# The first expert block gathers its rows by the id list, as the other blocks do

## The edit

Block 0 of each layer takes its rows from `x_hat` by the id list. The pick matmuls, the one-hot matrices and the high and low copies of the normalised rows are gone. Chunks 4 and 5 wait for the normalised rows instead of the picks. Each id now has a row of 64 int32 (256 B) to itself in `slot_ids`, and a scatter writes whole such rows. In layer 0 the three broadcast loads of the next norm (`norm_pool(pool, 2)`) are issued before the scatters instead of after them, once the logits are done.

```diff
+ID_ROW = 64
-        slot_ids = [... (Y_BLOCKS * P, 1), I32 ...]
+        slot_ids = [... (Y_BLOCKS * P, ID_ROW), I32 ...]
         def index_load(sp, layer):
             sp.wait_ge(id_put, 128 * (layer + 1))
-            sp.dma_start(IDX, slot_ids[layer].rearrange("(b p) o -> p (b o)", p=P),
+            sp.dma_start(IDX, slot_ids[layer][:, 0:1].rearrange("(b p) o -> p (b o)", p=P),
         def rows_gather(pool, layer, b, G, first=False):
-            hold(pool, xt_T, G + layer)
+            if not first:
+                hold(pool, xt_T, G + (-1))
         def first_load(sp, layer, c0, base):
                 if i == RING:
-                    sp.wait_ge(picked, 2 * layer + 2)
+                    sp.wait_ge(n_rows, TT * (4 if layer else 1) + 1)
+                if i == MOE_RING:
+                    index_load(sp, layer)
...
                 expert_chunk(sp, layer, ["gate", "up"][i // 4], i % 4, 0, i % MOE_RING, used)
-                if i == 5:
-                    index_load(sp, layer)
         def put_ids(pool, layer):
-                    in_=SLOTS[:, j:j + 1], in_offset=None,
+                    in_=SLOTS[:, j:j + ID_ROW], in_offset=None,
         def moe(layer, n0):                      # GpSimd
                 put_rows(pool, layer)
+                if layer == 0:
+                    hold(pool, lg_ps, TT)
+                    norm_pool(pool, 2)
                 put_ids(pool, layer)
-                if layer == 0:
-                    norm_pool(pool, 2)
                 hold(pool, idx_in, 16 * (layer + 1))
...
-                rows_gather(pool, layer, 1, base + 1)
+                rows_gather(pool, layer, 0, base + (layer + 1), first=(layer == 0))
+                hold(pool, xr_in, base * 16 + 16 * (layer + 1))
+                rows_gather(pool, layer, 1, base + (layer + 2))
             def moe(layer, n0):                  # TensorE
                 route_pe(pe, layer)
-                pe.wait_ge(routed, layer + 1)
-                pe.wait_ge(n_lo, TT * (2 if layer == 0 else 5))
-                pick_tokens(pe, layer, 0)
-                pick_tokens(pe, layer, 1)
-                pe.wait_ge(xr_done, layer * 2 + 2)
+                pe.wait_ge(xr_in, base * 16 + 16 * (layer + 1))
                 transpose_tokens(pe, base + layer)
             def moe(layer, n0, gate_count):      # VectorE
                 route_dve(dve, layer, o)
-                first_pick(dve, o)
                 route_rest_dve(dve, layer, o)
```

More of the change, by code:

```diff
@@ L78, in shape_constants @@
         decay[h] = np.where(rel >= 0, np.exp(rel * log_gamma[h]), 0.0) * RK ** -0.5
-    slots = np.zeros((P, 2 * TT + Y_BLOCKS), np.int32)
+    slots = np.full((P, 2 * ID_ROW + 2 * TT), NO_ROW, np.int32)
     slots[:, 0:2 * TT] = np.arange(2 * TT)[None, :] * P + np.arange(P)[:, None]
-    empty = np.full(Y_BLOCKS * P, NO_ROW, np.int32)
-    empty[::P] = SPARE_ROW
-    slots[:, 2 * TT:] = empty.reshape(P, Y_BLOCKS)
+    slots[0, ID_ROW + 2 * TT:] = SPARE_ROW
     return {"table": table, "rope": rope, "decay": decay.astype(np.float32), "slots": slots}
@@ L150, in build_trunk @@
         x_hat = [nc.dram_tensor(f"x_hat{i}", (2 * T + 1, D), F32, kind="Internal").ap() for i in range(2)]
-        slot_ids = [nc.dram_tensor(f"slot_ids{i}", (Y_BLOCKS * P, 1), I32, kind="Internal").ap() for i in range(2)]
+        slot_ids = [nc.dram_tensor(f"slot_ids{i}", (Y_BLOCKS * P, ID_ROW), I32, kind="Internal").ap() for i in range(2)]
         raw_arrived = [sem(f"raw_arrived{s}") for s in range(MOE_RING)]
@@ L542, in index_load, with rows_gather @@
             sp.wait_ge(id_put, 128 * (layer + 1))
-            sp.dma_start(IDX, slot_ids[layer].rearrange("(b p) o -> p (b o)", p=P),
+            sp.dma_start(IDX, slot_ids[layer][:, 0:1].rearrange("(b p) o -> p (b o)", p=P),
                          allow_slow_non_contiguous=True).then_inc(idx_in, 16)
-        def rows_gather(pool, layer, b, G):
+        def rows_gather(pool, layer, b, G, first=False):
             pool.tensor_copy(GATHER_IDX, IDX[:, ds(b, 1)]).then_inc(gather_idx_set, 1)
             hold(pool, gather_idx_set, G)
-            hold(pool, xt_T, G + layer)
+            if not first:
+                hold(pool, xt_T, G + (-1))
             pool.indirect_dma_start(
@@ L587, in by_pair @@
             return rows.rearrange("q (m p k) -> q m k p", p=P, k=2)
[L589 to L598, removed]
         def transpose_tokens(pe, g):
@@ L644, in first_pe @@
                 expert_mms(pe, c0 + 4 + m, m, XTH, XTL, UP_PS)
-            pe.wait_ge(xr_in, base * 16 + 16)
+            pe.wait_ge(xr_in, g * 16 + 32)
             transpose_tokens(pe, g + 1)
@@ L660, in expert_pe @@
             pe.wait_ge(hid_lo, B * 2)
-            pe.wait_ge(xr_in, B * 16 + 16)
+            pe.wait_ge(xr_in, g * 16 + 32)
             transpose_tokens(pe, g + 1)
@@ L690, in y_out_pool @@
             ).then_inc(y_store, 16)
[L692 to L695, removed]
         def tokens_hi(act, g):
@@ L838, in build_trunk @@
         IDX = sc(10820, Y_BLOCKS).bitcast(I32)
-        SLOTS = sc(10848, 2 * TT + Y_BLOCKS).bitcast(I32)
+        SLOTS = sc(10848, 2 * ID_ROW + 2 * TT).bitcast(I32)
+        NO_IDS = SLOTS[:, ID_ROW + 2 * TT:]
         GATHER_IDX, SCATTER_IDX = sc(10820 + Y_BLOCKS, 1).bitcast(I32), sc(10821 + Y_BLOCKS, 1).bitcast(I32)
@@ L854, in moe_norm_act @@
             norm_act_stats(act, n, o)
-            def rows(t):
-                act.wait_ge(n_rows, TT * n + t + 1)
-                act.activation(rows_hi[:, t, :], norm_row(n, t), ACT.Copy).then_inc(n_hi, 1)
+            act.sem_inc(n_hi, TT)
             for t in range(TT):
-                rows(t)
                 act.wait_ge(n_T, TT * n + t + 1)
@@ L864, in moe_norm_dve @@
         def moe_norm_dve(dve, n, o):
[L865 to L868, removed]
             for t in range(TT):
                 norm_dve_rows(dve, n, t, o)
-                if t:
-                    lo(t - 1)
-            lo(TT - 1)
+            dve.sem_inc(n_lo, TT)
         def moe_norm_pe(pe, n):
@@ L990, in route_pe @@
                              stop=True).then_inc(rank_ps, 1)
[L992 to L997, removed]
         def put_rows(pool, layer):
@@ L1293, in moe_prelude @@
                     for i in range(2):
-                        pool.dma_start(slot_ids[i].rearrange("(p b) o -> p (b o)", p=P), SLOTS[:, 2 * TT:]).then_inc(y_store, 16)
+                        pool.dma_start(slot_ids[i].rearrange("(b p) c -> p b c", p=P),
+                                       NO_IDS.rearrange("p (o c) -> p o c", o=1).broadcast_to([P, Y_BLOCKS, ID_ROW])).then_inc(y_store, 16)
                 pool.dma_start(WR[:, :, 0:NG], k_rows(io["moe_w_group"][layer:layer + 1], 8, 0)).then_inc(lg_in, 16)
@@ L1304, in moe @@
                 put_rows(pool, layer)
+                if layer == 0:
+                    hold(pool, lg_ps, TT)
+                    norm_pool(pool, 2)
                 put_ids(pool, layer)
-                if layer == 0:
-                    norm_pool(pool, 2)
                 def body(b, B):
-                    hold(pool, xr_in, B * 16)
-                    rows_gather(pool, layer, b + 1, B + 1)
+                    hold(pool, xr_in, B * 16 + 16 * (layer + 1))
+                    rows_gather(pool, layer, b + 1, B + (layer + 2))
                     y_out_pool(pool, layer, b - 1, B - 1)
@@ L1314, in moe @@
                 if layer == 1:
-                    hold(pool, xr_in, base * 16)
-                rows_gather(pool, layer, 1, base + 1)
+                    hold(pool, xr_in, base * 16 + 16)
+                rows_gather(pool, layer, 0, base + (layer + 1), first=(layer == 0))
+                hold(pool, xr_in, base * 16 + 16 * (layer + 1))
+                rows_gather(pool, layer, 1, base + (layer + 2))
                 n, N = blocks(pool, layer, n0, body)
@@ L1395, in moe @@
                 base = 0 if layer == 0 else n0
-                token_rows(act, layer)
                 tokens_hi(act, base + layer)
```

## The computation

```python
t = h.reshape(n_tok, dm)                       # normalised, modulated rows
g_idx = argmax(t @ w_group + b_group)          # one group of four
top_w, top_i = top_k(softmax(e_sel), 2)        # two experts inside it
expert_id = g_idx[:, None] * 4 + top_i
order = argsort(flat_e)                        # 1024 slots, sorted by expert
dest = padded_starts[sorted_e] + (arange(m) - starts[sorted_e])
buf_tok = zeros(rows).at[dest].set(flat_tok[order])
xb = t[buf_tok].reshape(n_blocks, 128, dm)     # blocks of 128 rows, one expert each
yb = (silu(xb @ w1[e]) * (xb @ w3[e])) @ w2[e]
out = zeros((n_tok, dm)).at[buf_tok].add(yb * buf_w[:, None])
```

## The kernel as it stood

| what | value |
|---|---|
| time, median of 3 | 2344.14 us (2342.89 to 2348.81) |
| profiled execution: its time, its span | 2339.69 us, 2338.1 us |
| TensorE matmul busy | 2069.6 us (89%) |
| VectorE, ScalarE, GpSimd busy | 1725.2, 1272.8, 284.1 us |
| routing done, first pick instruction on VectorE, layer 0 and layer 1 | 575.91 and 1679.09 us |
| pick matmuls on TensorE, layer 0 | 578.91 to about 584.9 us |
| first transpose of block 0's rows, its first expert matmul, layer 0 | 585.58 and 589.23 us |
| eight scatters of ids on GpSimd, layer 0 | 579.98 to 591.99 us |
| index load issued, layer 0 | 602.58 us |

### Profiler output for the unedited kernel

The page is one execution under the profiler, slowest core; times in us unless marked ns, Lnnn a source line. Parts: engine busy times, 40 slices in busy tenths (PEclk is TensorE's granted clock), DMA queues, the critical chain, the costliest instruction groups (busy, mean ns, idle before and its releaser), DMA issues.

```text
span 2338.1 us, 30507 instructions
## 1 busy us (share of the span) xinstructions
PE 2069.6 (89%) x9456; PEld 1671.3 (71%) x9456; DVE 1725.2 (74%) x1573; ACT 1272.8 (54%) x1200; POOL 284.1 (12%) x288
## 2 busy tenths in 40 slices
PE   4889999996799999999994987777589999999993
PEld 2768686865588888888873774645568888888882
DVE  4758686867488888888886425545668888888884
ACT  1231323233477777777773325354357777777772
POOL 1000000002211112111110000000202111112100
PEclk8899999996899999999996987787589999999997
DMA  7645565643999999999983210102389999999992
GB/s 280 223 148 200 175 205 175 207 161 110 293 357 376 381 389 381 366 377 380 371 332 137 90 64 19 63 18 74 126 323 365 382 383 368 377 393 372 375 363 110
DMA packets 147709, 601.45 MB, mean 257 GB/s; under 512 B 24075, under 2 KB 32395, under 8 KB 93776
## 3 DMA queue, kind: packets, MB, share of 16 engines
q1 hardware_dynamic: 128368, 560.00, 64.1%
q0 software_dynamic: 19296, 40.90, 5.1%
HBM read 592.02 MB, written 28.93 MB: 266 GB/s over the span
## 4 chain that ended last, share of the span: by engine, by line
PE 77%; DVE 9%; issue 5%; DMA 5%; ACT 3%; POOL 1%; SPq 0%; DVEq 0%; ACTq 0%; POOLq 0%
PE acc L280 17%; PE acc L282 17%; PE acc L281 17%; PE aux L280 5%; PE aux L281 5%; PE aux L282 5%; PE aux L1543 2%; DVE scratch L392 2%; PE aux L602 1%; PE aux L623 1%; ACT w_raw L1439 1%; PE acc L882 1%; DVE small L1805 1%; DMA w_raw<-in_ada_w 1%; PE aux L355 1%
## 5 line engine op out<-in xcount | busy, mean ns | idle before, releaser
L275 DVE TENSOR_TENSOR w_lo<-w_raw,w_hi 128x2048 fp32r<-128x2048 f32 x328 | 748.1, 2288 | 119.7 <-ACT w_hi L268 110.0
L268 ACT ACTIVATE w_hi<-w_raw 128x2048 fp32r<-128x2048 f32 x328 | 627.6, 1917 | 378.5 <-PE acc L282 150.7
L280 PE MATMUL acc<-w_hi,act_hi 128*128 128x512 f32 (+1 forms) x2016 | 776.8, 385 | 36.5 <-DVE w_lo L275 19.5
L282 PE MATMUL acc<-w_hi,act_lo 128*128 128x512 f32 (+1 forms) x2016 | 766.8, 380 | 0.0
L281 PE MATMUL acc<-w_lo,act_hi 128*128 128x512 f32 (+1 forms) x2016 | 766.4, 380 | 0.0
L280 PEld LDWEIGHTS acc<-w_hi,act_hi 128*128 128x128 f32 x2016 | 386.5, 192 | 124.2 <-issue 34.3
L282 PEld LDWEIGHTS acc<-w_hi,act_lo 128*128 128x128 f32 x2016 | 385.1, 191 | 71.6
L281 PEld LDWEIGHTS acc<-w_lo,act_hi 128*128 128x128 f32 x2016 | 385.8, 191 | 67.5
L275 DVE TENSOR_TENSOR w_lo<-w_raw_more,w_hi 128x2048 fp32r<-128x2048 f32 x140 | 320.9, 2292 | 111.9 <-ACT w_hi L268 111.9
L268 ACT ACTIVATE w_hi<-w_raw_more 128x2048 fp32r<-128x2048 f32 x140 | 268.2, 1915 | 76.0 <-PE acc L282 32.5
L280 PE MATMUL aux<-w_hi,act_hi 128*128 128x512 f32 x560 | 222.2, 397 | 5.6 <-DVE act_lo L735 5.6
(11 more groups left out here) (237 smaller groups left out, 1705.9 us busy)
## 6 DMA issues: line engine op xcount, KB each, us to landing
w_raw<-in_moe_w SPq DMA_DIRECT2D x280, 1024.0 KB, 7.2
w_raw_more<-in_moe_w SPq DMA_DIRECT2D x140, 1024.0 KB, 7.2
w_raw<-in_ada_w SPq DMA_DIRECT2D x48, 1024.0 KB, 5.3
w_raw<-in_ret_w_in SPq DMA_DIRECT2D x24, 1024.0 KB, 5.2
w_raw<-in_kv_ada_w SPq DMA_DIRECT2D x8, 1024.0 KB, 5.1
w_raw<-in_ret_w_out SPq DMA_DIRECT2D x8, 1024.0 KB, 5.0
x_hat<-scratch POOLq DMA_DIRECT2D x16, 512.0 KB, 4.2
w_raw<-in_kv_w SPq DMA_DIRECT2D x8, 1024.0 KB, 6.4
```

What stands on the lines that cost most here:

```text
L268: eng.activation(WH[:, wslot, :], raw_slot(rslot), ACT.Copy).then_inc(hi_done, 1)
L275: eng.tensor_tensor(WL[:, wslot, :], raw_slot(rslot), WH[:, wslot, :].bitcast(F32), ALU.subtract).then_inc(raw_used, 1)
L280: nc.tensor.matmul(out_ap, ah, wh, start=first, stop=False)
L282: return nc.tensor.matmul(out_ap, al, wh, start=False, stop=last)
```

## Expected

TensorE sets the pace once expert weights stream, so block 1's start counts. The serial way to the first rows loses 2.3 us in layer 0 and 7.4 in layer 1, some 9 us together: 2353 us, range 2337 to 2368.

## On the chip

The kernel now needs 1.2% more time.

The changed kernel took 2373.68 us (median, 2368.67 to 2378.26) against 2343.51 us for the kernel before in the same rounds: 30.2 us slower, ratio 1.0123 (interval 1.0093 to 1.0153). The profiled execution has a span of 2372.1 us, 34.0 longer than before.

What follows compares the result with a forecast made beforehand.

Steps and rivals of the forecast that it cites:

- entering the steady state sets the time: Experts: TensorE is busy for all of a 200 us stretch, so what counts is when block 1's first matmul starts.
- the row splits were worth nothing: Before the experts: the dropped row splits ran beside PE-bound logits, so removing them gains nothing.
- The cost of the fills and the early chunks: Ahead of the id scatters, layer 0: no cost counted; issue of the ids starts near 577 us and ends near 588.
- The way to the first rows: Serial path to block 0, layer 0: ids land 592, rows gathered 606.5, first matmul 610 us, 21 us later than before.
- Block 0's length and the warm start of block 1: Block 0 takes 22.4 us plus 1.8 for a cold start; block 1 then starts warm at 634.2 us in layer 0.
- layer 1 loses more than layer 0: Start of block 1 in each layer: 2.3 us lost in layer 0, 7.4 us in layer 1.
- The other side, 2337 us by quick ids: Ids land within 2 us, read in 4, gathered in 4: first matmul near 602, gain about 7 us; faster 0.15.

## Afterwards

### Why the prediction had the direction right and the size wrong

The prediction was 2353 us, some 9 us slower, with a range of 2337 to 2368 and a chance of 0.52 for slower by over 0.3%. The kernel took 2373.7 us, 30.2 us slower, outside the range.

**The main cause.** The change costs in two places. From the rank matmuls inside routing to block 1 the kernel loses 5.3 us in layer 0 and 12.1 us in layer 1, because block 0's rows now wait for eight id scatters, the read back of the list and the gather, where before they were picked on chip while the ids were still being scattered. Ahead of that, layer 0 loses 13.2 us, because two things delay the router's small loads: the fills (the id list must be filled with "no row" before the scatters, and spread to 256 B an id the two layers' lists are 1.5 MB) and two 1 MB weight chunks that are now loaded early. The sum is 30.6 us. With the fills issued behind the router's loads the kernel took 2359.9 us, 20.6 us over the kernel before in its rounds instead of 30.2, and the 13.2 us shrank to 0.3. With picks kept and the spread list alone, fills late, it took 2327.4 us, 32.5 us less than that on the same chip. With the fills late and block 0 gathered by constant ids (other rows, the same work), so that block 0 doesn't wait for the list, it took 2315.7 us.

**That entering the steady state sets the time: held.** TensorE ran 927 instructions in 200 us against 928 before, and in the change and five variants of it the shifts of three stretches (from the last store of modulation rows in layer 0 to the rank matmuls, and from the rank matmuls to block 1 in each layer) add up to the measured difference within 2.4 us.

**That the row splits were worth nothing: held.** With the fills issued behind the router's loads, the stretch from the last modulation row's store to the rank matmuls is 43.3 us without the splits, and 43.1 in the kernel before, with them.

**The cost of the fills and the early chunks: left out of the sum, and the largest error.** The prediction started the ids near 577 us, as if nothing ahead of routing changed; the first scatter went out at 591.33. It put at nothing, and gave no reason, what the spread list asks for there. One column of 24 x 128 ids became 768 KB per layer's list, both issued in layer 0 by GpSimd before the router's weights. In the changed kernel the router's 8 KB bias load landed 15.3 us after its issue, against 3.0 us before, and was issued 1.9 us later after the store. The early loads of chunks 4 and 5 add to it: with them but no big fill (ids of 4 B) that load took 6.6 us, with the fill but without them (picks kept) 10.3, with both 15.3. The Trainium skill, page "DMA: Bandwidth & Descriptors", section "Issuing engines are not separate DMA queues", says that DMAs from SyncE, ScalarE and GpSimd end on the same 16 engines and interleave there; the trace agrees, since SyncE's two chunks delayed GpSimd's bias load by 5.0 us (15.3 against 10.3). Why the two parts together cost more than their sum (13.2 against 8.0 and 2.8) stays open.

**The way to the first rows: a little long.** The prediction had 34.1 us from the end of routing to block 0's first matmul; it was 31.1 in layer 0 and 32.3 in layer 1. The last scatter landed in 2.1 us (4 estimated), the list in 3.5 (6.2 taken from the kernel before), the rows in 7.6 and 8.2 (7 estimated). In the kernel before, the ids and the list moved among weight loads; here weights started only behind the list, and then ran beside the gather (414 GB/s). With constant ids, ahead of those chunk loads, layer 0's gather took 5.0 us.

**Block 0's length and the warm start of block 1: the step that failed after routing.** The prediction took 24.2 us for block 0 (its matmuls at the steady rate, with a cold start), and that block 1 then starts warm, at the high clock. Measured: 28.3 us (621.33 to 649.63) and 28.9 us (1732.59 to 1761.49), and a cold start again (granted clock 0.72 over the first 10 us of block 1, after 1.00 from 630 to 640 us). The weights were there, as the prediction said, but block 0 has no down matmuls of an earlier block behind which the rows of block 1 could be transposed and split. Around 646 us in the changed kernel (start, duration, engine, line; idle before in brackets):

```profile
644.91 1.11 PE L591 MATMUL aux<-table,scratch 128*128 128x128 f32 x8
...
646.06 1.02 ACT L683 ACTIVATE act_hi<-aux 128x1024 fp32r<-128x1024 f32 x1 [1.70 <-PE aux L591]
...
647.09 1.22 DVE L742 TENSOR_TENSOR scratch<-acc,scratch 128x1024 f32<-128x1024 f32 x1
...
648.22 1.22 DVE L687 TENSOR_TENSOR act_lo<-aux,act_hi 128x1024 fp32r<-128x1024 f32 x1
...
649.63 0.79 PE L279 MATMUL acc<-w_hi,act_hi 128*128 128x512 f32 x1 [3.61 <-issue]
```

TensorE sits idle for 3.6 us while ScalarE copies the high part and VectorE, busy with a weight chunk and block 0's hidden product, comes to the low part. Its next matmuls run at 0.43 us instead of 0.23. The kernel before has a wait in the same place, which the prediction could have read there:

```profile
630.07 0.79 PE L280 MATMUL acc<-w_hi,act_hi 128*128 128x512 f32 x1 [4.76 <-issue]
```

The 630.1 us that the prediction took for the kernel before holds this wait and was put right for the cold start; its time for the changed kernel had neither. That is 4.1 us of length and 1.8 us of slow start in layer 0, 4.7 and 1.8 in layer 1. With these terms the prediction's own losses per layer (2.3 and 7.4 us), less the shorter way to the first rows (3.0 and 1.8 us), come out: layer 0, 2.3 - 3.0 + 4.1 + 1.8 = 5.2 (measured 5.3); layer 1, 7.4 - 1.8 + 4.7 + 1.8 = 12.1 (measured 12.1). No run took the wait away, so its cause is read from the trace and not tested.

**That layer 1 loses more than layer 0: held.** In the changed kernel both layers take about the same from the rank matmuls to block 1 (66.1 and 67.9 us). Before, layer 0 took 5.0 us longer than layer 1 (60.8 against 55.8), in part (3.2 us) as its ids landed 11.5 us after the last issue instead of 8.3 and held up chunks 6 and 7. So there was less to lose in layer 0.

**The other side, 2337 us by quick ids:** this needed ids that land within 2 us and are read in 4, and a gather of 4. The ids did land in 2.1 us and were read in 3.5, but the gather took 7.6, and the terms left out above (13.2 us ahead of routing, block 0's length, block 1's slow start) were left out here too.

The direction was right for the reason given, the serial way to the first rows; the size was not, and with the fills out of the way the loss is still 20.6 us, about twice the forecast.

### What to carry to other kernels

An on-chip pick that runs while an id list is still being written keeps that list off the path to the first matmul; replacing it by a gather puts every step of the list there, however few matmuls it saves. The pick has a price too: rows gathered by ids that need no waiting were worth 11.7 us over it. When a buffer is padded to make its writes quick, count its initial fill too, and issue it behind every small load that something waits for: here, with picks kept, the padding was worth 11.9 us with late fills and 5.9 with early ones. After a pipeline's first stage, look at what the following stage's operands hide behind; here the first block had no work to cover the 3.6 us in which the next block's transposed rows were split.

### What the runs showed of the hardware

- 4 B and 256 B id scatters landed nearly alike in the kernels that gather block 0, where no weights moved beside them (the last one of layer 1 in 2.14 us both ways, that of layer 0 in 3.27 and 2.14). Beside weight loads, in layer 1 of the kernels with picks, they differed: 8.34 us after issue for the 4 B ids, 3.27 us for the 256 B rows in the same place. So the spread layout paid where the queues were loaded, and on the changed kernel's quiet path it saved in layer 0 about 1 us in landing and 1 us in reading the list. The Trainium skill, page "DMA: Bandwidth & Descriptors", section "Specifications", puts the least transfer for full rate at 512 B, with a read-modify-write below; both sizes are under it, and the loaded runs here still tell the two apart.
- The time GpSimd took to issue the eight scatters didn't depend on the size of an id's row: 12.0 us in layer 0 and 12.3 in layer 1 from the first issue to the end of the last in both layouts, with the third and fourth slower each time (2.1 to 2.4 and 1.9 us against 1.0).
- An 8 KB load took 2.7 to 15.3 us to land by what was issued around it: 2.7 to 3.0 with no big transfer ahead of it, 6.6 just behind two 1 MB loads, 10.3 behind 1.5 MB of fills, 15.3 with both.
